# The mixer's TensorE waits: on a counting instruction, or on the product itself

## The chip, the cores and the metric

The kernel runs on one core of a Trainium2 chip. The metric is the device time of one execution in microseconds; the median of three runs counts. Engines are named as in the profile: PE is TensorE's products, PEld its weight loads, DVE is VectorE, ACT ScalarE, POOL GpSimd, SP SyncE; a q behind a name is that engine's sequencer.

## The reference, cut to what matters

One layer of a streaming encoder is computed for a prompt of 2048 tokens and a sample of 32. An input projection feeds four mixers of width 512: an RG-LRU, an RWKV-7 time mixing (B), a Mamba-2 state space scan (C) and an HGRN2 (D). Their gated outputs are concatenated and projected, and cross-attention into 256 memory tokens follows. The change lies in the pass that computes B, C and D. What these three compute, per head of width 64:

```python
# B, RWKV-7, one step per token
sa = einsum('bhvk,bhk->bhv', S, -kk_t)
S = S * w_t + sa[..., None] * (kk_t * a_t) + v_t[..., None] * k_t
y = einsum('bhvk,bhk->bhv', S, r_t)
# C, state space scan in chunks
scores = einsum('bclhn,bcshn->bclsh', C, B) * decay * dt
y = einsum('bclsh,bcshp->bclhp', scores, x) + einsum('bclhn,bchpn,bclh->bclhp', C, hin, exp(acs))
# D, HGRN2 in chunks
o = einsum('blhk,bhkv->blhv', q * exp(b), S) + einsum('bthk,bshk,btshk->btsh', q, k, dec) @ v
```

All of it is float32.

## The kernel before, in words

The program runs five passes one after the other: the projection (`project_pass`), the memory's weights (`memory_pass`), the mixer (`mixer_pass`, tag mixp), the output projection (`out_pass`) and the attention. The mixer works through 17 tiles in turn: 16 tiles of 128 prompt tokens, each of NCH = 2 chunks of L = 64 tokens (index k), and one tile with the 32 sample tokens. B needs the inverse of a triangular 64x64 matrix for each head; it is built by doubling, in levels 2, 4, 8, 16 and 32.

Each engine has its own program, written out by hand in the order in which it runs, and the engines meet through semaphores that count named steps. `pe_s`, `v_s`, `a_s`, `g_s` count the steps of PE, DVE, ACT and POOL for the body of a tile; `pe_f`, `v_f`, `a_f`, `g_f` count those of the front, which is the state space part and the start of B's inverse of the next tile, interleaved with the body. `pe_s.did("sa0")` lets a product count a step when it ends; `pe.wait_ge(*v_s.at("sa0_0"))` makes PE wait until DVE has done its own. ACT, POOL and most of DVE run loops over pairs of tiles; PE's program is written out straight for all 17 tiles (`straight`, line 1542).

A wait written with `wait_ge` is not an instruction of its own. It is collected and goes to the next instruction that PE is given. In `mixer_pass` that next instruction is always the counting one, because each place with a wait calls `settle()` (line 1869) before its first product:

```python
def settle():
    pe.sem_inc(waits_met, 1)
```

It adds one to a semaphore `waits_met` on which nobody waits, so nothing but the place of the wait depends on it. One such instruction takes up to two waits; where a place has three, an event instruction of its own carries the third (lines 1574, 1893 and 2001).

The places that the prediction names, in the order in which PE comes to them in a tile, with the line of the code:

- `tu_level(4)`, `tu_level(16)`, `tu_level(32)` (line 2023): the products of an inverse's level wait for DVE's `qi4_0`, `qi16_0`, `qi32_0`, k = 0 first. `q_level` (line 2016) waits for two semaphores, ACT's `tu` and POOL's `lev`.
- `front_cb` (line 1900): two products; the second waits for the first (`cb0`), a wait of PE for itself. DVE's `cb` follows, then `d_last_dt`, which needs ACT's `d_last_exp`, then the scores and `qi32_0`.
- `front_ssd` (line 1918): its second half waits for its first (`ssd_inter0`).
- The RWKV chain (line 2124 on), for each k: products `rhs` (they wait for DVE's `wkv0` at k = 1), DVE's copy, products `sa` (wait for `rhs`), DVE's copy, products `kv` (wait for `sa`), DVE's sum and decay `wkv`. `outputs_rwkv` and `outputs_hgrn` fill in between.
- The norms (line 2170 on): `yb_mean`, DVE's `yb_centred`, ACT's `yb_square`, `yb_var`; before the last, `head_level` (line 1998) for the next tile waits for DVE's `t0`, POOL's `lev2` and ACT's `yd_ln`.

In the other passes there is no counting call on PE: `group` (line 1123), `rwkv_norm` (line 1163) and the attention's `product` (line 3236) put `wait_ge` straight ahead of their products.

Of the kernel before, what the change touches and what calls it, by code (L numbers as in the profile page):

```python
# [1407 lines left out]
def mixer_pass(nc, tag, T, TS, TT, L, pc, h_ends, r_ends, dts, yt, constants, states_out, ahead, ahead_in, top, gate_io0):  # L1408
# [22 lines left out]
    with ExitStack() as ctx:  # L1431
# [75 lines left out]
        waits_met = sem("waits_met")  # L1507
# [353 lines left out]
        def _(pe):  # L1861
# [6 lines left out]

            def settle():

                pe.sem_inc(waits_met, 1)

            def tile_of(b, n=4):
# [15 lines left out]
            def front_sums(j, prev):  # L1889

                if prev:
                    pe.wait_ge(*v_s.at("att"))
                    pe.wait_ge(*a_s.at(f"hk_key{rows[-1].start}"))
                settle()
                for h in range(HEADS):
                    row = dt_in[j][0:TT, 1, h:h + 1].broadcast_to([TT, P])
                    last = mm(tile_of(3 + h // 4)[:, h % 4, :], row, c["triu"][0:TT, 0:TT])
                last.then_inc(*pe_f.did("sums"))

            def front_cb(j):  # L1900

                pe.wait_ge(*v_f.at("seg"))
                settle()
                mm(ps[0:TT, 0, 0:TT], xbc[j][halves[0], 4, :], xbc[j][halves[0], 5, :]).then_inc(*pe_f.did("cb0"))
                pe.wait_ge(*pe_f.last())
                settle()
                mm(ps[0:TT, 0, TT:2 * TT], xbc[j][halves[1], 4, :], xbc[j][halves[1], 5, :]).then_inc(*pe_f.did("cb"))

            def front_x_tok(j, prev):
                if prev:  # L1910
                    pe.wait_ge(*a_s.at(f"hv_tok{rows[-1].start}"))
                pe.wait_ge(*v_f.at("cb"))
                settle()
                for t in range(4):
                    pe.transpose(ps[0:TT, 5, t * P:(t + 1) * P], xbc[j][:, t, :], ident[:, :])
                pe.transpose(ps[0:TT, 0, 0:P], xbc[j][:, 4, :], ident[:, :]).then_inc(*pe_f.did("x_tok"))

            def front_ssd(j, state):

                ssd_h = state[1]  # L1920

                pe.wait_ge(*v_f.at("x_dd"))
                pe.wait_ge(*a_f.at("b_tok"))
                settle()
                for h in range(HEADS):
                    mm(tile_of(3)[halves[h % 2], h // 2, :], x_dt[0:TT, h, :], seg[0:TT, h, :])
                for h in range(4):
                    last = mm(tile_of(4)[halves[h % 2], h // 2, :], ssd_h[halves[0], h, :], xbc[j][halves[0], 5, :])
                last.then_inc(*pe_f.did("ssd_inter0"))
                pe.wait_ge(*pe_f.last())  # L1930
                settle()
                for h in range(4, HEADS):
                    mm(tile_of(4)[halves[h % 2], h // 2, :], ssd_h[halves[1], h - 4, :], xbc[j][halves[1], 5, :])
                for g in range(2):
                    last = mm(ps[halves[g], 5, 0:4 * HEAD], b_tok[0:TT, halves[g]],
                              x_dd[0:TT, 4 * g:4 * g + 4, :].rearrange("p h v -> p (h v)"))
                last.then_inc(*pe_f.did("ssd"))

            def front_norm():

                pe.wait_ge(*a_f.at("yc_square"))
                settle()
                for t in range(4):
                    last = mm(ps[:, 0, 0:TT], c["ones"][:, :], yc2[:, t, :], t == 0, t == 3)
                last.then_inc(*pe_f.did("yc_ms"))
# [45 lines left out]
            def head_scores(j):  # L1991

                pe.wait_ge(*v_f.at("ssd_state"))
                settle()
                scores(5, bneg[j], j).then_inc(*pe_f.did("mt"))
                by_head(4, lambda hh, q, k: chunk(kr[j][halves[hh], q, 0, :], k), chan(bneg[j]), L).then_inc(*pe_f.did("n_off"))

            def head_level():

                pe.wait_ge(*g_f.at(f"lev2_{rows[-1].start}"))  # L2000
                pe.wait_ge(*v_f.at("t0"))
                settle()
                for k in range(NCH):
                    of_chunk(6, 0, lev[2], tinv, k).then_inc(*pe_f.did(f"q2_{k}"))

            def head_nt(j):

                pe.wait_ge(*a_f.at("yc_ln"))
                settle()
                scores(3, khat[j], j).then_inc(*pe_f.did("nt"))  # L2010

            def body(j, n, more, state, coming):
# [3 lines left out]
                def q_level(m):  # L2016
                    for k in range(NCH):
                        pe.wait_ge(*a_s.at(f"tu{m // 2}_{k}_{rows[-1].start}"))
                        pe.wait_ge(*g_f.at(f"lev{m}_{rows[-1].start}", 1))
                        settle()  # L2020
                        of_chunk(6, 0, lev[m], tinv, k).then_inc(*pe_s.did(f"q{m}_{k}"))

                def tu_level(m):
                    for k in range(NCH):
                        if m == 2:
                            pe.wait_ge(*v_f.at(f"qi2_{k}_{rows[-1].start}", 1))
                            if k:
                                pe.wait_ge(*a_s.before())
                        else:
                            pe.wait_ge(*v_s.at(f"qi{m}_{k}_{rows[-1].start}"))  # L2030
                        settle()
                        if m != c["levels"][-1]:
                            of_chunk(1, 0, uinv, qi, k)
                        of_chunk(1, 4 * L, qi, uinv, k).then_inc(*pe_s.did(f"tu{m}_{k}"))

                pe.wait_ge(*g_f.at(f"u0{rows[-1].start}", 1))
                settle()
                tu_level(2)
                pe.wait_ge(*v_f.at("nt_qt", 1))
                settle()  # L2040

# [9 lines left out]
                ready(pe, j, n)  # L2051
                settle()
                last = by_head(0, chan(hk[j]), chan(hq[j]), L)
# [8 lines left out]
                pe.wait_ge(*v_s.at(f"b_key{rows[-1].start}"))  # L2062
                settle()
                by_head(4, chan(hk2[j]), eye, HEAD)
                by_head(5, chan(hv[j]), eye, HEAD).then_inc(*pe_s.did("h_keys"))
                tu_level(8)
                if more:
                    in_ready(pe, jn, nn)
                    front_sums(jn, True)
                else:  # L2070
                    pe.wait_ge(*v_s.at("att"))
                    pe.wait_ge(*a_s.at(f"hk_key{rows[-1].start}"))
                    settle()
                    turn_states(lambda k: (prompt[0][NCH % 2], prompt[1])[k][:, :, :], 3)
# [5 lines left out]
                pe.wait_ge(*a_s.at(f"hv_tok{rows[-1].start}"))  # L2080
                settle()
                def states():
# [12 lines left out]
                pe.wait_ge(*v_s.at(f"qi{c['levels'][-1]}_{NCH - 1}_{rows[-1].start}"))  # L2095
                settle()
                states().then_inc(*pe_s.did("h_kv"))
                pe.wait_ge(*a_s.at(f"tu{c['levels'][-1]}_{NCH - 1}_{rows[-1].start}"))
                settle()
                def outputs_hgrn():  # L2100

                    pe.wait_ge(*v_s.at("h_states"))
                    settle()
                    for k in range(NCH):
# [19 lines left out]
                for k in range(NCH):  # L2124
                    now = wkv[k % 2]
                    if k:
                        pe.wait_ge(*v_s.at(f"wkv{k - 1}"))
                        settle()
                    for h in range(HEADS):
# [9 lines left out]
                    pe.wait_ge(*v_s.at(f"rhs{k}_{rows[-1].start}"))  # L2139
                    settle()  # L2140
                    for h in range(HEADS):
# [5 lines left out]
                    pe.wait_ge(*v_s.at(f"sa{k}_{rows[-1].start}"))  # L2147
                    settle()
                    for h in range(HEADS):
# [12 lines left out]
                if more:  # L2162
                    head_scores(jn)
                else:
                    pe.wait_ge(*v_s.at(f"wkv{NCH - 1}"))
                    settle()
                    turn_states(lambda k: (wkv[NCH % 2], state[1])[k][:, :, :], 5)
                pe.wait_ge(*a_s.at("yd_copy"))
                settle()
                w = valid(more)  # L2170
                mm(tile_of(7)[:, :, w], c["headmean"][:, :], yd2[:, :, w]).then_inc(*pe_s.did("yd_ms"))
                pe.wait_ge(*a_s.at("yb_copy"))
                settle()
                mm(tile_of(2)[:, :, w], c["headmean"][:, :], yb[:, :, w]).then_inc(*pe_s.did("yb_mean"))
# [3 lines left out]
                pe.wait_ge(*a_s.at("yb_square"))  # L2178
                settle()
                mm(tile_of(2)[:, :, w], c["headmean"][:, :], yb2[:, :, w]).then_inc(*pe_s.did("yb_var"))  # L2180
# [1224 lines left out]
```

## Time and profile before

| | us |
|---|---|
| median of 3 runs | 3278.24 (3275.75 to 3278.87) |
| the profiled execution, its own time | 3278.53 |
| its span, first to last instruction | 3276.8 |
| PE busy | 3045.2 (93%) |
| PEld busy | 2669.1 (81%) |
| DVE busy | 1650.7 (50%) |
| ACT busy | 930.3 (28%) |
| POOL busy | 325.5 (10%) |
| mean granted TensorE clock | 0.977 of full speed |

Busy times are sums over an engine's instructions, and a busy PE overlaps with its own weight loads. The profile's list of waits counts only idle times of an engine of more than 0.15 us and names who ended them; "issue" stands where no wait that the profile knows was the cause. A timeline row has the start, the time from the start of the first to the end of the last of x instructions, the engine, the line of the code, the operation, out<-in, the shape and, in square brackets, the idle time before it and its releaser. The products and weight loads of the mixer are all recorded at line 1867 (the helper `mm`), and DVE's at lines 2213 to 2222, so they are told apart by their tiles: `mixp_sa<-mixp_ps` is the copy of step `sa`, `mixp_qi<-mixp_ps` step `qi`.

### The profile page before, as it was taken

How to read it: one execution, taken by the hardware profiler on the slowest of the kernel's cores; microseconds unless marked ns; L12 is line 12 of the kernel's file. 1: busy time of each engine (PE TensorE's matmuls, PEld its weight loads, DVE VectorE, ACT ScalarE, POOL GpSimd, SP SyncE). 2: the span in 40 equal slices, each digit the busy share in tenths (PEclk: the TensorE clock that was granted, in tenths of full speed). 3: DMA queues.
4: the chain of work that ended last, by engine and by line, in shares of the span. 5: the costliest groups of instructions: out<-in, count | busy, mean ns of one | idle time of the engine just before them, and what ended most of it. 6: DMA issues, size and time to landing. Idle time of an engine off the chain costs nothing. (4 is left out here: it accounts for less than half of the span.)

```text
span 3276.8 us, 72012 instructions
## 1 busy us (share of the span) xinstructions
PE 3045.2 (93%) x31012; PEld 2669.1 (81%) x31012; DVE 1650.7 (50%) x2521; ACT 930.3 (28%) x1779; POOL 325.5 (10%) x332
## 2 busy tenths in 40 slices
PE   5999999999999999795898999999889999789998
PEld 4999999989999999554777888878777888578876
DVE  7576544566424444233666666666555322344443
ACT  3477533452212222001232323232223111211111
POOL 5000000000000000201232322323210000000000
PEclk9999999999999999897999999999999999899999
DMA  5011222331265222534233433342243433432221
GB/s 122 28 43 43 86 87 80 111 117 61 69 66 104 95 99 93 198 150 114 70 99 82 109 84 107 78 110 80 67 128 111 128 115 109 185 122 71 103 87 46
DMA packets 394545, 315.85 MB, mean 96 GB/s; under 512 B 88016, under 2 KB 362704, under 8 KB 393264
## 3 DMA queue, kind: packets, MB, share of 16 engines
q1 hardware_dynamic: 372000, 303.25, 31.6%
q0 software_dynamic: 2304, 8.39, 0.6%
q8 instruction: 215, 3.52, 0.4%
q10 hardware_dynamic: 19984, 0.35, 0.4%
q14 instruction: 42, 0.34, 0.0%
HBM read 191.78 MB, written 120.15 MB: 95 GB/s over the span
## 5 line engine op out<-in xcount | busy, mean ns | idle before, releaser
L1116 PE MATMUL in_ps<-in_hT_high,in_w_high 128*128 128x420 f32 x2080 | 752.6, 362 | 7.6 <-POOL in_hT_low L501 7.6
L1116 PE MATMUL in_ps<-in_hT_high,in_w_low 128*128 128x420 f32 x2080 | 736.2, 354 | 0.0
L1116 PE MATMUL in_ps<-in_hT_low,in_w_high 128*128 128x420 f32 x2080 | 736.0, 354 | 0.0
L1116 PEld LDWEIGHTS in_ps<-in_hT_high,in_w_high 128*128 128x128 f32 x2080 | 392.9, 189 | 33.2 <-issue 21.6
L1116 PEld LDWEIGHTS in_ps<-in_hT_low,in_w_high 128*128 128x128 f32 x2080 | 392.2, 189 | 13.0 <-issue 6.4
L1116 PEld LDWEIGHTS in_ps<-in_hT_high,in_w_low 128*128 128x128 f32 x2080 | 392.5, 189 | 7.3
L2879 PE MATMUL mixo_ps<-mixo_w_high,mixo_y_high 128*128 128x512 f32 x512 | 160.4, 395 | 2.3 <-DVE mixo_w_low L2848 2.3
L2879 PE MATMUL mixo_ps<-mixo_w_low,mixo_y_high 128*128 128x512 f32 x512 | 161.7, 396 | 0.0
L2879 PE MATMUL mixo_ps<-mixo_w_high,mixo_y_low 128*128 128x512 f32 x512 | 160.7, 395 | 0.0
L1765 ACT ACTIVATE mixp_tu_inv<-mixp_ps 128x512 f32<-128x512 f32 (+1 forms) x170 | 94.3, 555 | 203.8 <-PE mixp_ps L1867 202.6
L830 DVE SCALAR_TENSOR_TENSOR in_outs<-in_th,in_ps 128x416 f32<-128x416 f32 x100 | 58.2, 585 | 175.8 <-ACT in_th L557 175.8
L2213 DVE TENSOR_TENSOR mixp_qi<-mixp_ps,mixc_eye 128x256 f32<-128x256 f32 x170 | 68.7, 419 | 131.4 <-PE mixp_ps L1867 129.2
L2837 DVE TENSOR_TENSOR mixo_x<-mixo_ps,mixo_gain 128x1024 f32<-128x1024 f32 x16 | 19.6, 1224 | 211.2 <-ACT mixo_small L2798 211.2
L1688 POOL TENSOR_TENSOR mixp_lev<-mixp_mt_pt,mixc_up 128x512 f32<-128x512 f32 x85 | 118.9, 1398 | 68.5 <-DVE mixp_mt_pt L2213 63.1
L557 ACT ACTIVATE in_th<-in_ps 128x416 f32<-128x416 f32 x100 | 51.8, 518 | 260.0 <-PE in_ps L1116 259.6
L1867 PE MATMUL mixp_ps<-mixp_tu_inv,mixp_qi 64*64 64x64 f32 x2720 | 110.7, 220 | 15.7 <-DVE mixp_qi L2213 12.4
L2879 PEld LDWEIGHTS mixo_ps<-mixo_w_high,mixo_y_high 128*128 128x128 f32 x512 | 96.2, 188 | 27.9 <-issue 4.0
L94 ACT ACT_TABLE_LOAD x50 | 64.2, 1283 | 183.9 <-PEq L2496 142.8
L2879 PEld LDWEIGHTS mixo_ps<-mixo_w_low,mixo_y_high 128*128 128x128 f32 x512 | 96.3, 188 | 22.8
L2879 PEld LDWEIGHTS mixo_ps<-mixo_w_high,mixo_y_low 128*128 128x128 f32 x512 | 96.6, 189 | 22.0
L1867 PEld LDWEIGHTS mixp_ps<-mixp_tu_inv,mixp_lev 64*64 64x64 f32 x2720 | 87.9, 135 | 31.7 <-issue 27.3
L1867 PEld LDWEIGHTS mixp_ps<-mixp_tu_inv,mixp_qi 64*64 64x64 f32 x2720 | 96.9, 136 | 19.6 <-issue 19.6
(491 smaller groups left out, 5758.8 us busy)
## 6 DMA issues: line engine op xcount, KB each, us to landing
pc<-in_outs SPq DMA_DIRECT2D x270, 208.0 KB, 2.0
in_w_tile<-in_w_in_dram SPq DMA_DIRECT2D x52, 512.0 KB, 3.9
mixp_rw_in<-pc SPq DMA_DIRECT2D x16, 1024.0 KB, 5.9
mixo_y_in<-yt SPq DMA_DIRECT2D x16, 1024.0 KB, 6.2
mixp_hg_in<-pc SPq DMA_DIRECT2D x16, 768.0 KB, 4.6
pc<-in_full SPq DMA_DIRECT2D x8, 1040.0 KB, 6.2
in_x_in<-in_x_prompt_dram SPq DMA_DIRECT2D x16, 512.0 KB, 3.8
mixp_kr<-pc SPq DMA_DIRECT2D x32, 256.0 KB, 2.9
```

Source lines behind the costliest of these rows:

```text
L94: act.add_instruction(mybir.InstLoadActFuncSet(name=nc.get_next_instruction_name(), act_func_set_id=6, engine=mybir.EngineType.Activation, ...
L557: act.activation(th[n % THS][:, :], ps[:, g, LEAD:LEAD + N], ACT.Tanh, scale=0.5).then_inc(act_took, 1)
L830: vec.scalar_tensor_tensor(dst[:, :], th[tanh_at[u, g] % THS][:, :], 1.0, ps[:, g, LEAD:LEAD + N], ADD, MUL).then_inc(bank_free, 1)
L1116: last = pe.matmul(o, left(a, k), right(b, k), start=p is passes[0], stop=p is passes[-1])
L1688: pool.tensor_tensor(o, a, b, op).then_inc(*steps.did(name))
L1765: act.activation(o, x, fn, scale=scale, **k).then_inc(*a_s.did(name))
L1867: return pe.matmul(o, a, b, start=start, stop=stop)
L2213: vec.tensor_tensor(o, a, b, op).then_inc(*steps.did(name))
L2837: vec.tensor_tensor(x1[j][:, :], flat(j), gain[:, :], ALU.mult).then_inc(gained, 1)
L2879: last = pe.matmul(ps[:, 2 * j + half, :], y[j][:, k, :], w[:, k, cols], start=k == 0 and y is y_high and w is w_high, stop=k == YT - 1 an ...
```

## The change

`settle()` and its 27 calls (44 executions per tile, with the loops) are taken out of PE's program of the mixer. No wait is taken out or moved past a product: each goes to the first product behind it. Where a place has one wait, no event instruction is left. Where two or more waits come ahead of one product, the first written stands at the product and the others stay on an event instruction ahead of it. The core of the diff:

```diff
-            def settle():
-
-                pe.sem_inc(waits_met, 1)
-
...
                 pe.wait_ge(*v_f.at("seg"))
-                settle()
                 mm(ps[0:TT, 0, 0:TT], xbc[j][halves[0], 4, :], xbc[j][halves[0], 5, :]).then_inc(*pe_f.did("cb0"))
                 pe.wait_ge(*pe_f.last())
-                settle()
                 mm(ps[0:TT, 0, TT:2 * TT], xbc[j][halves[1], 4, :], xbc[j][halves[1], 5, :]).then_inc(*pe_f.did("cb"))
...
                         pe.wait_ge(*a_s.at(f"tu{m // 2}_{k}_{rows[-1].start}"))
                         pe.wait_ge(*g_f.at(f"lev{m}_{rows[-1].start}", 1))
-                        settle()
                         of_chunk(6, 0, lev[m], tinv, k).then_inc(*pe_s.did(f"q{m}_{k}"))
...
                             pe.wait_ge(*v_s.at(f"qi{m}_{k}_{rows[-1].start}"))
-                        settle()
                         if m != c["levels"][-1]:
                             of_chunk(1, 0, uinv, qi, k)
...
                     if k:
                         pe.wait_ge(*v_s.at(f"wkv{k - 1}"))
-                        settle()
...
                     pe.wait_ge(*v_s.at(f"rhs{k}_{rows[-1].start}"))
-                    settle()
...
                     pe.wait_ge(*v_s.at(f"sa{k}_{rows[-1].start}"))
-                    settle()
...
                 pe.wait_ge(*a_s.at("yb_square"))
-                settle()
                 mm(tile_of(2)[:, :, w], c["headmean"][:, :], yb2[:, :, w]).then_inc(*pe_s.did("yb_var"))
```

The other calls go in the same way. The counting calls that SP's program has are left as they are.

## Rows read from the trace of the kernel before

**Rows 1.** Busy time of the engines in the mixer's prompt tiles (engine, busy, count).
```profile
1540.00:2349.00 809.00, 739.56 (x17902) 650.09 (x17898) 507.05 (x851) 246.11 (x480) 217.13 (x165) 0.99 0.34 90
```

**Rows 2.** Waits of PE there: total us, times, longest us.
```profile
PE mixp_ps L1867 <- issue: 19.5, 23, 2.1
PE mixp_ps L1867 <- DVE mixp_qi L2213: 18.0, 39, 0.9
PE mixp_ps L1867 <- DVE mixp_sa L2222: 10.2, 17, 1.1
```

**Rows 3.** Event instructions by source line: count, duration in ns min/median/max.
```profile
L1871 PEldq EVENT_SEMAPHORE  x750: 51/51/554, 1504.7 to 2452.3; - x188
```

**Rows 4.** Timeline of the step sa0 of one tile, wait behind a counting instruction.
```profile
2104.08 0.42 DVE L2222 COPY mixp_sa<-mixp_ps 128x256 f32<-128x256 f32 x1 [2.08 <-PE mixp_ps L1867]
2104.62 0.23 PEld L1867 LDWEIGHTS mixp_ps<-mixp_sa,mixp_b_key 64*64 64x64 f32 x4 [0.72 <-issue]
2104.65 0.34 PE L1867 MATMUL mixp_ps<-mixp_sa,mixp_b_key 64*64 64x64 f32 x4 [0.62 <-DVE mixp_sa L2222]
```

**Rows 5.** Timeline in the projection, wait written straight ahead of the product (line 1167).
```profile
400.29 0.64 ACT L651 ACTIVATE in_lru_th<-in_full,in_rw_vec 128x416 f32<-128x416 f32 x1
...
400.98 0.30 PEld L1169 LDWEIGHTS in_ps<-in_lru_th,in_headones 128*128 128x128 f32 x2 [0.61 <-ACT in_lru_th L651]
400.98 0.62 PE L1169 MATMUL in_ps<-in_lru_th,in_headones 128*128 128x416 f32 x1 [0.26 <-ACT in_lru_th L651]
```

**Rows 6.** Timeline of PE: steps sa0 (no late wait) and sa1 (late wait).
```profile
2103.35 0.68 PE L1867 MATMUL mixp_ps<-mixp_rhs,mixp_tu_inv 64*64 64x64 f32 x16
...
2108.65 0.68 PE L1867 MATMUL mixp_ps<-mixp_rhs,mixp_tu_inv 64*64 64x64 f32 x16
```

**Rows 7.** The page's costliest groups: the projection's first pass of products.
```profile
L1116 PE MATMUL in_ps<-in_hT_high,in_w_high 128*128 128x420 f32 x2080 | 752.6, 362 | 7.6 <-POOL in_hT_low L501 7.6
```

**Rows 8.** Timeline of PE: the second half of front_ssd.
```profile
2102.18 0.65 PE L1867 MATMUL mixp_ps<-mixp_xbc,mixp_ssd_h 64*64 64x128 f32 x8 [0.16 <-PE mixp_ps L1867]
```

**Rows 9.** Timeline of DVE, from qi16_0 to qi32_0.
```profile
2091.04 0.89 DVE L2213 TENSOR_TENSOR mixp_qi<-mixp_ps,mixc_eye 128x256 f32<-128x256 f32 x2 [5.86 <-PE mixp_ps L1867]
...
2094.75 0.42 DVE L2213 TENSOR_TENSOR mixp_cb<-mixp_ps,mixc_triu 128x256 f32<-128x256 f32 x1 [0.89 <-PE mixp_ps L1867]
2095.41 0.17 DVE L2213 TENSOR_TENSOR mixp_d_last<-mixp_d_last,mixp_dt_in 128x8 f32<-128x8 f32 x1 [0.23 <-ACT mixp_d_last L1762]
...
2096.82 0.74 DVE L2213 TENSOR_TENSOR mixp_qi<-mixp_ps,mixc_eye 128x256 f32<-128x256 f32 x2
```

**Rows 10.** Timeline of ACT in the same stretch.
```profile
2093.73 0.60 ACT L1765 ACTIVATE mixp_tu_inv<-mixp_ps 128x512 f32<-128x512 f32 x1 [0.34 <-PE mixp_ps L1867]
2094.23 1.05 ACT L1762 ACTIVATE mixp_seg<-mixp_seg 128x1024 f32<-128x1024 f32 x1
```

**Rows 11.** Timeline of DVE in the RWKV chain: wkv0's sum, rhs1, sa1.
```profile
2105.85 0.42 DVE L2213 TENSOR_TENSOR mixp_wkv<-mixp_wkv,mixp_ps 128x256 f32<-128x256 f32 x1 [1.35 <-PE mixp_ps L1867]
...
2108.08 0.42 DVE L2222 COPY mixp_rhs<-mixp_ps 128x256 f32<-128x256 f32 x1 [0.23 <-PE mixp_ps L1867]
...
2109.37 0.42 DVE L2222 COPY mixp_sa<-mixp_ps 128x256 f32<-128x256 f32 x1 [0.27 <-PE mixp_ps L1867]
```

**Rows 12.** Timeline of DVE: the copy behind `head_scores`.
```profile
2117.56 1.22 DVE L2213 TENSOR_TENSOR mixp_mt_pt<-mixp_ps,mixc_causal 128x1024 f32<-128x1024 f32 x1 [2.97 <-PE mixp_ps L1867]
```

**Rows 13.** Timeline of ACT and PE there: yb_square, yb_var.
```profile
2121.32 0.63 ACT L1765 ACTIVATE mixp_yb<-mixp_yb 128x512 f32<-128x512 f32 x1 [0.42 <-DVE mixp_yb L2213]
...
2122.09 0.67 PE L1867 MATMUL mixp_ps<-mixp_yb,mixc_headmean 128*128 128x512 f32 x1
```

**Rows 14.** Timeline of PE: the first product after qi4_0.
```profile
2132.05 0.68 PE L1867 MATMUL mixp_ps<-mixp_qi,mixp_tu_inv 64*64 64x64 f32 x16 [0.31 <-DVE mixp_qi L2213]
```

**Rows 15.** Timeline of PE: a gap in the middle of a group of products.
```profile
1781.88 0.21 PE L1867 MATMUL mixp_ps<-mixp_v_tok,mixp_nt_qt 64*64 64x64 f32 x1 [1.47 <-issue]
```

**Rows 16.** The page's DMA queues: packets, MB, share of 16 engines.
```profile
q8 instruction: 215, 3.52, 0.4%
```

More of the change, by code:

```diff
@@ L2001, in head_level @@
                 pe.wait_ge(*v_f.at("t0"))
-                settle()
                 for k in range(NCH):
@@ L2008, in head_nt @@
                 pe.wait_ge(*a_f.at("yc_ln"))
-                settle()
                 scores(3, khat[j], j).then_inc(*pe_f.did("nt"))
@@ L2019, in q_level @@
                         pe.wait_ge(*g_f.at(f"lev{m}_{rows[-1].start}", 1))
-                        settle()
                         of_chunk(6, 0, lev[m], tinv, k).then_inc(*pe_s.did(f"q{m}_{k}"))
@@ L2030, in tu_level @@
                             pe.wait_ge(*v_s.at(f"qi{m}_{k}_{rows[-1].start}"))
-                        settle()
                         if m != c["levels"][-1]:
@@ L2036, in body @@
                 pe.wait_ge(*g_f.at(f"u0{rows[-1].start}", 1))
-                settle()
                 tu_level(2)
                 pe.wait_ge(*v_f.at("nt_qt", 1))
-                settle()
                 by_head(3, chan(rv[j]), eye, HEAD)
@@ L2051, in body @@
                 ready(pe, j, n)
-                settle()
                 last = by_head(0, chan(hk[j]), chan(hq[j]), L)
@@ L2062, in body @@
                 pe.wait_ge(*v_s.at(f"b_key{rows[-1].start}"))
-                settle()
                 by_head(4, chan(hk2[j]), eye, HEAD)
@@ L2072, in body @@
                     pe.wait_ge(*a_s.at(f"hk_key{rows[-1].start}"))
-                    settle()
                     turn_states(lambda k: (prompt[0][NCH % 2], prompt[1])[k][:, :, :], 3)
@@ L2080, in body @@
                 pe.wait_ge(*a_s.at(f"hv_tok{rows[-1].start}"))
-                settle()
                 def states():
@@ L2095, in body @@
                 pe.wait_ge(*v_s.at(f"qi{c['levels'][-1]}_{NCH - 1}_{rows[-1].start}"))
-                settle()
                 states().then_inc(*pe_s.did("h_kv"))
                 pe.wait_ge(*a_s.at(f"tu{c['levels'][-1]}_{NCH - 1}_{rows[-1].start}"))
-                settle()
                 def outputs_hgrn():
                     pe.wait_ge(*v_s.at("h_states"))
-                    settle()
                     for k in range(NCH):
@@ L2127, in body @@
                         pe.wait_ge(*v_s.at(f"wkv{k - 1}"))
-                        settle()
                     for h in range(HEADS):
@@ L2139, in body @@
                     pe.wait_ge(*v_s.at(f"rhs{k}_{rows[-1].start}"))
-                    settle()
                     for h in range(HEADS):
@@ L2147, in body @@
                     pe.wait_ge(*v_s.at(f"sa{k}_{rows[-1].start}"))
-                    settle()
                     for h in range(HEADS):
@@ L2165, in body @@
                     pe.wait_ge(*v_s.at(f"wkv{NCH - 1}"))
-                    settle()
                     turn_states(lambda k: (wkv[NCH % 2], state[1])[k][:, :, :], 5)
                 pe.wait_ge(*a_s.at("yd_copy"))
-                settle()
                 w = valid(more)
@@ L2172, in body @@
                 pe.wait_ge(*a_s.at("yb_copy"))
-                settle()
                 mm(tile_of(2)[:, :, w], c["headmean"][:, :], yb[:, :, w]).then_inc(*pe_s.did("yb_mean"))
@@ L2178, in body @@
                 pe.wait_ge(*a_s.at("yb_square"))
-                settle()
                 mm(tile_of(2)[:, :, w], c["headmean"][:, :], yb2[:, :, w]).then_inc(*pe_s.did("yb_var"))
```

## The prediction

> **What bounds the kernel now.** I read the time slices first, then the table of stretches, the list of waits, the instructions of single lines, and last the timelines of a tile. The slices show PE nearly always busy, so a gain must come out of PE's time. The table of stretches, taken over 1540 to 2349 us where the mixer works through prompt tiles, has PE busy for 739.6 of 809.0 us at a granted clock of 0.99, which is close to the higher level of 2.4 GHz [rows 1]; DVE is busy for 507, ACT for 246. PE sets the pace there, and some 69 us are left in which it stands still; only these can be won. The list of waits says on whom it stands: DVE's `qi` steps, DVE's `sa` step, and "issue", 23 gaps that nobody ended [rows 2]. Idle times up to 0.15 us are not in that list, so short ones must be sought in the timeline.
>
> The counting instructions ran 750 times, about 44 in each of the 17 tiles [rows 3]. The median is 0.051 us; 750 of these are 38 us, but that is the sequencer's time and not yet PE's.
>
> **What one costs where a wait is late.** At sa0 DVE's copy ends at 2104.08 + 0.42 = 2104.50. PE's weight load begins at 2104.62 and its product at 2104.65: 0.12 and 0.15 behind the release [rows 4]. The projection has the other form, a wait straight ahead of its product: ACT ends at 400.29 + 0.64 = 400.93, load and product both begin at 400.98, 0.05 behind [rows 5]. The difference is 0.10 for the product by these two rows; start and end are rounded to 0.01, and I take 0.09, with 0.08 and 0.11 as ends. The saving should still be there at the end of a group: the 16 products of sa0, which follow other products without a stop, and those of sa1, which begin after a late wait, both take 0.68 us [rows 6]. A group that starts 0.09 earlier thus ends 0.09 earlier.
>
> The Trainium skill, page "Advanced Engine Details and Errata", section "Sequencer and Instruction Queues", speaks against this: an engine's instructions are pushed into a queue and wait there for their semaphores, while a control instruction is run by the sequencer, with other instructions still read and queued meanwhile. By that rule a product behind a counting instruction would be ready in the queue and start as soon as one with its own wait. The 0.12 against 0.05 of the two loads does not agree with it here; I keep the rule as the first rival.
>
> **What one costs where the wait is long met.** The sequencer has then run ahead and the instruction is covered by products that are still running. It costs nothing as long as they last, and its removal brings nothing. What replaces it is a wait on the weight load. The projection's 260 groups each begin with such a wait, and the whole idle time at their first products is 7.6 us, all of it put down to POOL's `in_hT_low` [rows 7]; a met wait costs there at most 7.6/260 = 0.03 us and probably nothing. Those are products of 128x420, though, and the mixer's are mostly 64x64. For these the trace has no direct wait that was met in time. The bounds are nothing and the 0.21 us of a single 64x64 product [rows 15] less the 0.03 by which neighbours follow each other ((0.68 - 0.21)/15, [rows 6]), if the load waited for the product ahead to end: 0.18. I take nothing, the value of the nearest row, and keep the other end as the last rival.
>
> **Which waits are late.** I followed one tile's list of PE's starts against its releasers, and ten places come 0.13 to 0.15 behind their releaser in nearly every tile: qi4_0 (idle 0.31 ahead of it, [rows 14]), qi16_0, cb0, qi32_0, ssd_inter0 (PE waits for itself, idle 0.16, [rows 8]), sa0, wkv0, rhs1, sa1 and yb_square (ACT ends at 2121.95, the product starts at 2122.09, [rows 13]). An eleventh is `head_level`, where two event instructions stand behind each other. Its last wait comes from DVE or POOL and stays on an event instruction, as the first written goes to the product; only one of two events goes.
>
> **Which of them pass their 0.09 on.** A stall that goes helps only if the next thing PE needs moves forward too.
> - cb0 does not. The copy of `cb` starts sooner, but the next DVE step, `d_last`, waits 0.23 us for ACT [rows 9]; the gain ends in that wait, which is longer than 0.09.
> - qi16_0 and qi32_0 do. ACT's copy of `tu_inv` follows PE at once (0.34 idle on PE), then comes the long exponential of `seg` [rows 10], then ACT's and DVE's `d_last`, then DVE's `qi` [rows 9]. So the 0.09 of qi16_0 travels through ACT to qi32_0's releaser, and that of qi32_0 adds to it.
> - ssd_inter0, sa0, wkv0, rhs1 and sa1 stand in one chain PE, DVE, PE; DVE idles for PE ahead of every step of it: 2.08 ahead of sa0 [rows 4], 1.35 ahead of the sum for wkv0, 0.23 and 0.27 ahead of rhs1 and sa1 [rows 11]. Each link gives its own 0.09.
> - The next tile's steps follow PE as well: DVE idles 2.97 us ahead of the copy behind `head_scores` [rows 12], so the earlier end of the chain is taken up and not lost against DVE.
> - yb_square: ACT has idled 0.42 for DVE ahead of it [rows 13], so what is won ahead, at `head_level`, ends here; its own 0.09 counts. qi4_0 follows behind products of the same tile; DVE follows PE there.
>
> That makes 9 places that count, cb0 and `head_level` not.
>
> **The sum.** 9 x 17 x 0.09 = 13.8 us. By 0.08 and 0.11 a place it is 12.2 and 16.8.
>
> **A second effect, of unknown sign.** The 23 gaps put down to "issue" are 19.5 us, 0.85 each [rows 2], and they fall in the middle of groups that wait for nobody [rows 15]. I read them as the fetch of the program: the instruction queue brings 215 packets with 3.52 MB, 16.4 KB each [rows 16]. This is an inference. About 29 instructions a tile go (15 event instructions stay, where two or three waits meet), so the borders between fetches move against the work. A gap that now falls into a late wait may come into the open, and the other way round: about the root of 23, times 0.85, so 4 us either way. I put nothing into the sum for it.
>
> The profiled execution took 3278.53 us (its span of 3276.8 and 1.7 around it): 3278.53 - 13.8 = 3264.7. The median is 0.29 below the profiled one, so 3264.4 of a run; I say 3264.5. With the place's price at its ends and the 4 us of the gaps the forecast's own range is 3258 to 3271.
>
> **The rivals.**
> - No gain: the product's late start is not the counting instruction's doing but comes with the mixer's small products, or the queue works as the rule says. For it: the two rows compared differ in shape and in engine released. Against it: the product of 128x512 after yb_square is 0.14 behind as well [rows 13], so the shape does not make it. 3278.
> - Half the gain: the inverse's places (qi4_0, qi16_0, qi32_0) and yb_square lose theirs as cb0 does, to ACT's chain or to DVE's. For it: DVE's 0.23 wait for ACT in just that stretch [rows 9]. Then 5 x 17 x 0.09 = 7.7, so 3270.6. Much the same time comes out if the change did less than it says, places with two or three waits on the path keeping their event.
> - More: cb0 and `head_level` pass theirs on, 11 x 17 x 0.09 = 16.8, and 29 x 17 = 493 fewer instructions save some fetches, about two of 0.85. 3278.2 - 18.5 = 3259.7. Against it: the idle times named above.
> - Slower: a 64x64 weight load that carries a wait is not drawn ahead of running products, even if its wait is met. Some 32 such waits a tile would pay, 544 in all; from 13.8/544 = 0.025 us each the gain is gone, from 0.038 it is slower by more than 0.2%. At half of the 0.18 worked out above it is 49 us, so 3278.2 - 13.8 + 49 = 3313. For it: no row shows this form. Against it: the projection's waits cost nothing to be seen [rows 7], and a late one shows load and product together [rows 5].
>
> **How the numbers follow.** 0.2% of 3278 is 6.6 us, about what a measurement of this kernel can tell from no change. Forecast 0.60, half the gain 0.14, more 0.10, none 0.10, slower 0.06. Faster by over 0.2% (below 3271.7) holds nearly all of the forecast, all of "more" and half of "half the gain": 0.58 + 0.10 + 0.07 = 0.75. Slower is 0.06, and 0.19 is left for no change. The range runs from 3257, below "more" less a part of the gaps' 4 us, to 3277, short of the case without gain; it leaves out that case, the slower one and little else.
>
> **What would show it.** In the profile after, no event at the counting line and some 15 event instructions a tile at the lines of the products; at sa0 load and product 0.05 behind DVE's end, and the load's releaser DVE in place of "issue"; PE's waits for `qi`, `sa` and for itself shorter by 0.09 each; DVE's wait for ACT at `d_last` longer by 0.09; the mixer's stretch shorter by about 14 us, all other passes as long as before. The prediction is wrong if the products still start 0.15 behind their releasers, if places with a met wait show new gaps at their weight loads, or if PE's waits shrink and others, on ACT or "issue", grow by as much.

## The result

| | median us | ratio to before, 95% interval |
|---|---|---|
| before (measured beside it) | 3276.99 | |
| after | 3243.52 (3239.99 to 3249.38) | 0.9901 [0.9884, 0.9919] |
| after, measured once more (e9) | 3240.60 | 0.9885 [0.9869, 0.9900] |

The kernel became 33 us faster in the first measurement and 37 in the second. Forecast were 13.8, in a range that ended at 3257: the sign was right and the size was not. The profiled execution of after is the slowest of its four (3249.38), so sums over the two traces come out at 29.2 us (spans 3276.8 and 3247.6).

The same stretch of the mixer as in [rows 1], with the columns given there:

```profile
1540.00:2349.00 809.00, 757.99 (x18494) 665.11 (x18491) 523.84 (x877) 253.75 (x497) 222.66 (x173) 0.99 0.35 92
```

In the same 809 us PE now has 18494 rows of products in place of 17902, 3.3% more (nearly every product of the program is recorded as two rows). The granted clock is the same 0.99, near 2.4 GHz, so the clock is not the reason.

Waits of PE in that stretch (total us, times, longest us), answering to [rows 2]:

```profile
PE mixp_ps L1867 <- DVE mixp_qi L2181: 17.8, 30, 0.9
PE mixp_ps L1867 <- DVE mixp_sa L2190: 8.5, 15, 1.0
PE mixp_ps L1867 <- DMA mixp_kr<-pc: 8.1, 1, 8.1
...
PE mixp_ps L1867 <- issue: 0.8, 2, 0.6
```

The waits for DVE's `qi` and `sa` changed little in total. The wait of 8.1 us for a load of the last tile is not new: before has one of 7.1 us at the same place, which falls behind 2349 there, so the 3.3% are a little too small. What went is "issue": 19.5 us in 23 gaps became 0.8 in two. Over the whole span the same row reads, first in before, then in after:

```profile
PE mixp_ps L1867 <- issue: 24.2, 30, 2.1
```

```profile
PE mixp_ps L1867 <- issue: 1.5, 3, 0.7
```

The step sa0 of one tile of after, answering to [rows 4]:

```profile
2084.64 0.42 DVE L2190 COPY mixp_sa<-mixp_ps 128x256 f32<-128x256 f32 x1 [1.99 <-PE mixp_ps L1867]
2085.12 0.20 PEld L1867 LDWEIGHTS mixp_ps<-mixp_sa,mixp_b_key 64*64 64x64 f32 x4 [0.67 <-DVE mixp_sa L2190]
2085.12 0.34 PE L1867 MATMUL mixp_ps<-mixp_sa,mixp_b_key 64*64 64x64 f32 x4 [0.53 <-DVE mixp_sa L2190]
...
2085.28 0.29 PE L1867 MATMUL mixp_ps<-mixp_v_tok,mixp_k_key 64*64 64x64 f32 x4
```

DVE ends at 2085.06; load and product begin 0.06 later, not 0.12 and 0.15. The load's releaser is DVE, where "issue" stood. The next products, 0.16 behind the first here, were 0.13 behind it in before (the same step, 2104.65 for the first):

```profile
2104.78 0.32 PE L1867 MATMUL mixp_ps<-mixp_v_tok,mixp_k_key 64*64 64x64 f32 x4
```

So 0.09 is won at the first product and 0.03 of it is lost again at the second.

The idle times of PEld changed names in the same way, before (first) and after, in the stretch from 1540 to 2349 us:

```profile
PEld mixp_ps L1867 <- issue: 143.0, 264, 2.3
```

```profile
PEld mixp_ps L1867 <- DVE mixp_qi L2181: 38.0, 48, 1.1
PEld mixp_ps L1867 <- issue: 30.5, 92, 0.8
```

The event instructions that stayed are at other lines. The largest group is `q_level`'s, eight a tile, answering to [rows 3]; behind it the page's instruction queue, three packets fewer than in [rows 16]:

```profile
L2005 PEldq EVENT_SEMAPHORE  x136: 51/51/485, 1540.2 to 2395.7; - x136
```

```profile
q8 instruction: 212, 3.47, 0.4%
```

**Where the time went.** From the first to the last product of the mixer it is 968.2 us before (1484.6 to 2452.8) and 929.4 after (1485.6 to 2415.0), 38.8 less. Two parts can be counted. A step list of all 601 products of a tile, with the median time from each product to the next over the tiles, gives 0.63 us a tile, 10.7 in 17, for the earlier starts. The "issue" gaps give 24.2 - 1.5 = 22.7. The other 5.4 us I could not put to one cause; gaps of under 0.15 us and gaps that ended in a wait for another engine are not in "issue".

Of the 38.8 us, 8.6 were given back at the end of the pass. PE's wait at the first product of the output projection, before and after:

```profile
PE mixo_ps L2889 <- PEq L1431: 3.5, 1, 3.5
```

```profile
PE mixo_ps L2857 <- PEq L1431: 12.2, 1, 12.2
```

All engines meet there, and SP comes last. Its issues at the end of the pass, before and after:

```profile
2410.60 31.46 SPq L1622 DMA_DIRECT2D w_out_sb<-in_w_out_dram  x9
...
2452.14 2.58 SPq L1672 DMA_DIRECT2D out_dram<-mixc_turn  x4
2456.59 0.39 SPq L2730 DMA_DIRECT2D mixo_y_in<-yt  x1
```

```profile
2411.85 4.12 SPq L1622 DMA_DIRECT2D w_out_sb<-in_w_out_dram  x2
...
2422.82 2.58 SPq L1672 DMA_DIRECT2D out_dram<-mixc_turn  x4
2427.27 0.39 SPq L2698 DMA_DIRECT2D mixo_y_in<-yt  x1
```

Before, the loads of `w_out_sb` were issued by 2442 and SP waited for the mixer's results to store them. After, SP issues them until 2416, when PE has already finished at 2415, and its stores last to 2425. The mixer also began 1.0 us later; the passes behind took 820.2 us in both. 38.8 - 8.6 - 1.0 = 29.2.

### The profile page after: what moved, and what is told of

Read it like the earlier page. It is cut to its first block and busy times, and to the rows that moved or that the text cites. A ratio compares the mean times of both kernels' runs of the same rounds, so it can differ in the third digit from the quotient of the medians.

```text
span 3247.6 us, 71467 instructions
## 1 busy us (share of the span) xinstructions
PE 3041.6 (94%) x31012; PEld 2665.3 (82%) x31012; DVE 1652.1 (51%) x2521; ACT 930.2 (29%) x1779; POOL 324.8 (10%) x332
## 5 line engine op out<-in xcount | busy, mean ns | idle before, releaser
L2847 PEld LDWEIGHTS mixo_ps<-mixo_w_low,mixo_y_high 128*128 128x128 f32 x512 | 96.2, 188 | 22.7
L3210 PE MATMUL att_ps<-att_qk_high,att_hT_high 128*128 128x512 f32 x256 | 104.8, 409 | 6.3 <-DVE att_qk_low L3119 6.3
```

The costliest lines, as they stand in the source:

```text
L2847: last = pe.matmul(ps[:, 2 * j + half, :], y[j][:, k, :], w[:, k, cols], start=k == 0 and y is y_high and w is w_high, stop=k == YT - 1 an ...
L3210: last = pe.matmul(ps[:, bank + half, :], a[:, k, :], b[:, k, cols], start=k == 0 and a is left[0] and b is high[w], stop=k == KT - 1 and ...
```

## The experiments

Two theories for the gaps to begin with. **Held sequencer:** a late wait on a counting instruction stops PE's sequencer, so the next block of its program is asked for too late; at a product the wait stands in PE's queue and the sequencer reads on. **Lucky borders:** shorter tiles moved the borders between blocks to places where nothing waits for them.

That the gaps are borders is seen in before's order of instructions. Counted in loads, products and events of PE from the mixer's first load on, 29 of the 30 "issue" gaps in its mixer end at number 189 or 190 modulo 256, the last at 191. And each of the 30 ends 1.27 to 1.64 us after the end of a transfer of 16384 bytes in the instruction queue. The transfers last as long in after as in before (median 1.02 and 0.96 us), but they begin later in before: the median is 1.3 us after PE has passed the border ahead, in after it is 0.6.

"Rows" in the expectations are these loads, products and events. In the table, "issue" is PE's row in the list of waits between 1540 and 2349 us (before: 19.5 in 23), and "tile" is the time of tiles without a gap, from one `yb_mean` to the next. Late places are the ten that the prediction lists.

| run | counting instructions on PE | us | ratio [95%] | issue us, times | tile us |
|---|---|---|---|---|---|
| before | 44 a tile, all with the waits | 3277 | | 19.5, 23 | 52.1 |
| after, e9 | none (15 events where waits meet) | 3243.5, 3240.6 | 0.9901, 0.9885 | 0.8, 2 | 51.5 |
| e1 | 26 without a wait, ahead of direct waits | 3241.7 | 0.9890 [0.9874, 0.9907] | 2.2, 5 | 51.5 |
| e2 | none; borders moved once | 3242.3 | 0.9900 [0.9883, 0.9916] | 0.7, 3 | 51.5 |
| e3 | as before but not at the ten late places | 3237.3 | 0.9887 [0.9870, 0.9904] | 0.2, 1 | 51.5 |
| e4 | at the ten late places only | 3255.1 | 0.9938 [0.9921, 0.9954] | 3.3, 8 | 52.1 |
| e5 | as e1, but with the wait at the ten | 3266.5 | 0.9968 [0.9955, 0.9982] | 17.2, 21 | 52.1 |
| e6 | as e1, but at the ten behind direct products, with the same wait | 3245.3 | 0.9900 [0.9874, 0.9925] | 6.4, 8 | 51.5 |
| e7, e10 | where waits meet, with two | 3238.2, 3238.9 | 0.9879, 0.9879 | 1.0, 2 and 1.5, 5 | 51.5 |
| e8 | as e4; borders moved once | 3257.2 | 0.9938 [0.9920, 0.9956] | 3.8, 7 | 52.1 |
| e11 | as before; borders moved once | 3282.6 | 1.0012 [1.0003, 1.0022] | 22.0, 22 (two rows) | 52.1 |
| e12 | as before, and ten without a wait | 3277.8 | 1.0001 [0.9990, 1.0013] | 24.6, 23 | 52.2 |

**e1: the program as long, the waits at the products.** In all 18 kinds of place with one wait:

```diff
+            count()
             pe.wait_ge(*v_s.at(f"wkv{k - 1}"))
             for h in range(HEADS):
```

> As after, but with one counting instruction put ahead of each wait at the places that have a single wait (26 a tile): it waits for nothing, and the wait stays at the product. PE's program is thus about as long as before's, and the borders between its fetched blocks drift through the tiles as before's did. Theory 'held sequencer' (a late wait on a counting instruction keeps PE's sequencer from reading on, so the next block of program is fetched too late): as after, about 3244 us, PE's 'issue' under 4 us. Theory 'lucky borders' (after's borders happen to fall where nothing waits for them): the gaps come back, 'issue' 15 to 25 us, about 3265 us.

Measured 3241.7 us, "issue" 2.2. As the held sequencer has it: 26 of the 32 instructions a tile that the change took out are back, and the gain stays. (The prediction counted 29: three of the event instructions that stay stood there before too.)

**e2: after, with moved borders.**

```diff
+            for _ in range(128):
+                pe.sem_inc(waits_met, 1)
             pe.wait_ge(states_set, 1)
```

> As after, with 128 counting instructions without a wait once ahead of the first tile, in the time in which PE waits for its first data. Every later border between fetched blocks moves by half a block against the work. Held sequencer: as after, within 4 us of 3244. Lucky borders: another draw of places; as a tile's borders repeat nearly every second tile, 'issue' of 10 to 30 us and 3255 to 3275 us.

Measured 3242.3 us, "issue" 0.7 in the prompt tiles. With e1, lucky borders are out as the cause of after's freedom from gaps.

**e3 and e4: one part of the change each.** e3 takes the counting instruction out at the late places alone, e4 everywhere else:

```diff
                 pe.wait_ge(*a_s.at("yb_square"))
-                settle()
```

> The kernel before, with the counting instruction left out only at the ten places that my prediction called late (qi4_0, qi16_0, cb0, qi32_0, ssd_inter0, sa0, wkv0, rhs1, sa1, yb_square). Both theories: tiles without a gap shorten by the whole direct gain, 52.15 to about 51.55 us. Held sequencer: most of 'issue' goes too, 24 to under 8 us, so 3245 to 3255 us in all. Lucky borders: 'issue' stays near 24 us, 3266 us.

> The reverse: the kernel after, with a counting instruction kept at the ten late places only. Both theories: tiles without a gap stay near 52.1 us. Held sequencer: 'issue' stays at 15 to 25 us, 3265 to 3278 us. Lucky borders: 'issue' at a new draw between 5 and 25 us, 3255 to 3278 us.

The "issue" rows between 1540 and 2349 us, e3 first, then e4:

```profile
PE mixp_ps L1867 <- issue: 0.2, 1, 0.2
```

```profile
PE mixp_ps L1867 <- issue: 3.3, 8, 0.9
```

e3 has the whole gain, 3237.3 us with "issue" at 0.2, and 34 counting instructions a tile still in place. So waits that are met in time may stand on a counting instruction at no cost, and the ten late ones are all there is to win. It went further than the 3245 to 3255 that I had expected. e4 shows the direct part as expected (tiles of 52.1 us), but its "issue" is 3.3 and not 15 to 25: the late waits alone don't bring the gaps back in full. I took it for a draw of the borders, and tested that in e5, e8, e11 and e12.

**e5 and e6: the hold with and without the late start.** Both have e1's number of instructions, and their borders fall on the same products as e1's. e5 puts the ten waits on the counting instructions, e6 leaves them at the products and holds the sequencer a few products further on:

```diff
e5                                                  e6
-   count()                                         -   count()
    pe.wait_ge(*v_s.at(f"sa{k}_..."))                   pe.wait_ge(*v_s.at(f"sa{k}_..."))
+   count()                                             for h in range(HEADS):
    for h in range(HEADS):                          +       if h == 2:
        ...                                         +           pe.wait_ge(*v_s.at(f"sa{k}_..."))
                                                    +           count()
```

> As e1, the same number of counting instructions at the same places, but at the ten late places the wait stands on the counting instruction again (as in the kernel before) and no longer on the product. The fetched blocks' borders drift through the tiles as in e1 and before. Theory 'held sequencer': 'issue' rises from e1's 2.2 to 10 to 25 us, tiles without a gap lengthen from 51.5 to about 52.2 us, 3262 to 3278 us in all. Theory 'number of events' (many waiting events together, not the late ones, make the gaps; e4's 5.0 us of 'issue' with ten late events a tile was no lucky draw): 'issue' stays at 5 us or less, about 3255 us.

> As e1 with as many counting instructions, but at the ten late places the counting instruction stands a few products behind the product and carries the same wait as the product: the product starts directly, while the sequencer is held at the counting instruction until the same release. Held sequencer: the direct gain stays (tiles without a gap 51.5 to 51.7 us) and the gaps come back, 'issue' 8 to 25 us, so 3250 to 3266 us. Theory 'late start' (the gaps came with the later start of the products, not with the hold): 'issue' stays at 2 us, about 3242 us.

PE's "issue" row in the stretch from 1540 to 2349 us, in e1, e5 and e6 in turn:

```profile
PE mixp_ps L1867 <- issue: 2.2, 5, 1.0
```

```profile
PE mixp_ps L1867 <- issue: 17.2, 21, 1.5
```

```profile
PE mixp_ps L1867 <- issue: 6.4, 8, 1.4
```

e5 against e1 is the clean pair: the same instructions, the same borders, ten waits moved by one instruction, and 15 us of gaps are there or not. One border in both, at the same product of the same tile (in the RWKV chain, in the group that waits for `wkv0`); first e5, then e1:

```profile
2001.35 0.28 PE L1867 MATMUL mixp_ps<-mixp_wkv,mixp_kr 64*64 64x64 f32 x2 [0.90 <-issue]
```

```profile
1983.11 0.33 PE L1867 MATMUL mixp_ps<-mixp_wkv,mixp_kr 64*64 64x64 f32 x4
```

In e5 PE stands still for 0.90 us in the middle of a group; in e1 it passes the border without a stop. The transfers of the instruction queue show what differs. In e5 PE had stood 0.67 us at the border before this one too, until 1993.07. The next transfer began only at 1998.80, 5.7 us later. In between, two counting instructions with late waits ended, each right after its release: that of ssd_inter0 at 1994.94 and that of sa0 at 1997.41. The transfer ended at 1999.90 and the gap 1.45 us after it. In e1 PE passed the border before at 1976.16; the next transfer began at 1976.86, 0.7 us later, and was long done when PE came to the border at 1983.1.

It is not this border alone. Over the prompt tiles the median time from PE's passing one border to the start of the next transfer is 0.7 us in e1, 0.9 in e6 and 1.25 in e5. So the blocks are fetched later in e5; that the held sequencer is what delays the fetch is my reading of it.

e6 keeps the direct gain and has 8 gaps of 6.4 us in place of e1's 5 of 2.2, in one profiled execution of each; their times don't tell them apart (0.9900 and 0.9890, with intervals that overlap). A hold with products that start in time thus brings some gaps, little more than a third of e5's, and fewer than the 8 to 25 us that the held sequencer was to give. Neither theory of this pair came out as stated: the hold alone doesn't explain e5's gaps, and why e5 has more stays open.

**e7: waits that meet.**

```diff
                 pe.wait_ge(*a_s.at(f"tu{m // 2}_{k}_..."))
                 pe.wait_ge(*g_f.at(f"lev{m}_...", 1))
+                settle()
```

> As after, but where two or three waits meet, the counting instruction that carries two of them is kept as before (15 a tile); the places with one wait have it at the product. These waits are mostly long met. Held sequencer and number of events: as after and e3, 3237 to 3245 us, 'issue' under 3 us. If waits split between an event and a product cost something of their own, it is faster than after, about 3236 us, as e3 was.

3238.2 us. To see whether it beats after, both ran again side by side:

> The kernel after once more, unchanged, beside the next one on the same chip: ratio 0.990 as first measured, 'issue' under 4 us.

> e7 once more, unchanged. If splitting two waits between an event and a product costs something, it stays 4 to 6 us (0.15%) below e9; if the difference was chance (its steps in PE's timeline are not shorter than after's), the two intervals lie over each other's medians.

0.9885 [0.9869, 0.9900] and 0.9879 [0.9862, 0.9896]: each interval holds the other's ratio, so no difference is shown.

**e8, e11, e12: was e4 a draw of the borders?** e8 is e4, e11 is before, each with the 128 instructions of e2's diff; e12 is before with two more `settle()` ahead of five waits.

> As e4 (counting instructions with the wait at the ten late places only), with 128 counting instructions without a wait once ahead of the first tile, so that the borders between fetched blocks fall half a block further on. e4's program has 2440 rows a tile, so that over two tiles its borders drift by only 16 rows (4880 - 19 x 256) and over the 16 tiles by 128: e4 saw one half of the places, this kernel sees the other half. If e4's 5.0 us of 'issue' was such a draw, the two halves average to e5's 17.4, so 'issue' is about 30 us here and the time some 20 us over e4's, 3270 to 3282 us. If e4's 5.0 us is what ten late events a tile make anywhere, 'issue' stays near 5 us, 3255 us.

> The kernel before, with 128 counting instructions without a wait once ahead of the first tile; all its borders between fetched blocks move by half a block, nothing else does. Before has 2441 rows a tile, so over two tiles its borders drift by 18 rows and they stay at much the same places, which e5 showed to matter: its gaps lay at the borders of the RWKV chain in every second tile. If the place of a border decides how much a held sequencer costs, 'issue' (beside the 18 us of the counting instructions themselves) falls from 24.2 to 5 to 15 us, 3258 to 3270 us. If the hold costs the same anywhere, 'issue' stays at 20 to 28 us, 3277 us.

> The kernel before with ten more counting instructions without a wait in each tile, two at each of five places where the sequencer is well ahead. 2451 rows a tile, so the borders drift by 38 rows over two tiles and see all places about equally. If places matter: 'issue' 6 to 15 us as in e4 and e8, 3258 to 3270 us, in spite of ten more instructions a tile. If the hold costs the same anywhere: 24 us or more, 3277 us or above.

All three went against the draw. e8 has 3.8 us, as e4 had 3.3, and not 30 (I had also misjudged e4's rows: a tile has 2419, not 2440, so its borders wander over all places anyway). Before keeps 22.0 and 24.6 us of gaps with borders elsewhere. So the place of the borders decides little for before and for e4. What separates e4 and e8 (3 to 4 us) from e5 (17.2) in the program is the 16 counting instructions a tile more, though these wait for nothing and in e1, where no wait stands on them, 26 of them go with 2.2. Late waits on counting instructions and many other counting instructions thus make most of the gaps together; e5's own borders were not moved, and e6, which has both, has fewer.

A hint at how is seen when the starts of 855 fetches (before, e4, e5, e8, e11, e12, prompt tiles) are laid over each other. The table has PE's events per us, within 0.1 us of each time ahead of the transfer's start, and those of them that had been released from a wait less than 0.08 us before. Over all the time it is 0.74 and 0.28.

| us ahead of the transfer | 2.5 | 1.9 | 1.2 | 1.0 | 0.8 | 0.6 | 0.3 | 0 |
|---|---|---|---|---|---|---|---|---|
| events per us | 0.61 | 0.73 | 1.60 | 0.71 | 0.39 | 0.50 | 0.88 | 0.78 |
| just released, per us | 0.32 | 0.37 | 0.58 | 0.25 | 0.09 | 0.07 | 0.24 | 0.22 |

Some 0.8 to 0.6 us ahead of a transfer events are rare; 1.2 us ahead of it they are most frequent, and twice as many waits as usual have just ended. I read it so: a fetch is asked for in a stretch in which the sequencer has no event at work, so each event puts it off, a held one for as long as it is held. The request itself is in no record, so this stays a reading, and it leaves open why e6 has fewer gaps than e5.

## Why the prediction was wrong

- **The cost of a late counting instruction: right at the product, but a third of it is lost within the group.** The step list has the first product 0.091 to 0.092 us earlier at qi16_0, ssd_inter0, sa0, wkv0 and rhs1, as the 0.09 of [rows 4, 5]. The product behind it follows 0.029 later than before, so 0.062 remain. I had taken the whole 0.09 to the group's end because two groups of before both last 0.68 [rows 6]; both stood behind a counting instruction and could not show what a direct wait does to the second product.
- **Which places pass it on: 9 were named; the list is another one.** cb0 does pass some on (0.09 at its place, where I had DVE's wait for ACT [rows 9] take it), and qi32_0 none (-0.02); between them the stretch gains what one place gives. qi4_0 gives nothing. `head_level`, which I had left out, starts 0.11 earlier, and yb_square, which I had counted, only takes 0.05 of that back. Together 0.63 a tile, 10.7 us and not 13.8. The places of ssd_inter0 and the RWKV chain all pass theirs on, as forecast.
- **Met waits cost nothing: right.** e3 keeps 34 counting instructions a tile at places that are met and is as fast as after; after's direct met waits show no new gaps. The rival "slower" and the rival "no gain" are out.
- **"A second effect, of unknown sign ... I put nothing into the sum for it": this step failed.** The gaps were rightly read as fetches of the program [rows 15, 16], but I took them for an accident of where the borders fall, to be drawn anew with 4 us either way. They hang on the late waits that stand on counting instructions: 24.2 us before, 1.5 after, 0.2 with the ten late waits alone on their products (e3), and 17 again when these ten go back onto counting instructions (e5 against e1). The 20 us and more that the forecast missed lie there. How such a wait makes the fetch late is not shown to the end.
- **The end of the pass** was not in the sum. SP's loads and stores gave 8.6 us back in the profiled execution; e9 and e1 show 10.3 and 7.5 for PE's wait at that place, in place of 3.5.

The Trainium skill, page "Advanced Engine Details and Errata", section "Sequencer and Instruction Queues", says that engine instructions wait for their semaphores in a queue, and that others can be read and queued while a control instruction is executed. The first half agrees with after: late waits that stand on products go with 0.8 us of "issue". The second half, if it is taken to hold while a control instruction waits for its own semaphore, does not agree with before, where the load behind such a counting instruction begins 0.12 us after the release [rows 4] and not 0.06 as in after, nor with e5, where the fetches come later than in e1. Read closely, the first half pointed to the gain that I left out.

## What to carry to other kernels

A wait that may come late belongs on the instruction that needs it; on an event instruction it delayed that instruction by 0.09 us here, its group by 0.06, and, as I read the runs, kept the sequencer from fetching its program in time. Gaps put down to "issue" in the middle of a group were, in this kernel, fetches of the program that came too late. Two signs show it: they lie at a fixed distance in instructions, and they end at a fixed time after a transfer in the instruction queue. Look at what the sequencer did in the microseconds before, and count them as time that can be won, not as noise. When one engine's stretch gets shorter, look at the end of the pass for who else must be done by then.

## What the runs showed that I had not expected

Counting instructions that wait for nothing are nearly free alone (e1: 26 a tile, "issue" 2.2) and dear beside ones with late waits (e5 against e4: "issue" 17.2 and 3.3, ratios 0.9968 and 0.9938). A counting instruction with the same late wait a few products further on is much cheaper than one ahead of the product (e6: 6.4). And the product behind a directly waiting one follows 0.029 us later than behind a counting instruction: at qi16_0, ssd_inter0, sa0, wkv0, rhs1 and sa1 of the step list.
